# Layer 0 gathers 128 of its 544 tokens as layer 1 does, and the row copies of u move out of the expert stage

### What is the reference?

```python
def peer(h, w_q, sub_k1, sub_k2, emb_u, emb_v):
    x = h.reshape(n, D)                                   # n = 544, D = 1024
    q = _standardize((x @ w_q).reshape(n, 8, 256))
    s1 = jnp.einsum('nhd,kd->nhk', q[..., :128], sub_k1)
    s2 = jnp.einsum('nhd,kd->nhk', q[..., 128:], sub_k2)
    v1, i1 = lax.top_k(s1, 16); v2, i2 = lax.top_k(s2, 16)
    ...                                                   # the 16 best of the 256 sums
    expert = jnp.take_along_axis(cand_i, top_j, axis=-1)  # i1 * 128 + i2
    gate = jax.nn.softmax(top_s, axis=-1)
    act = gelu(jnp.einsum('nd,nhkd->nhk', x, emb_u[expert])) * gate
    return jnp.einsum('nhk,nhkd->nd', act, emb_v[expert])
```

### Which lines change?

Layer 0 uses the same expert stage as layer 1, and the stage that is dense for all tokens goes. Each layer's copy of u by rows is now made in its own stages ahead of the experts: 70 blocks in GLA or MLA and 18 in the close behind it are transposed by VectorE, and 40 in the search by TensorE, with ScalarE copying from PSUM. SyncE queues a block's load when the block two before has been read, and its stores behind that, between the weights that it loads. In GLA of layer 0 the buffers of the blocks lie in the tile x, which is loaded again at the stage's end; elsewhere they lie at the end of the arena. The search holds its queries in three PSUM banks rather than five. The diff, cut to its core:

```diff
+HEAD_TURNS, CLOSE_TURNS = 70, 18
+VEC_TURNS = HEAD_TURNS + CLOSE_TURNS
+PE_TURNS = NK - VEC_TURNS
...
+        class RowsOfU:
+            def __init__(self, l):
+                self.l = l
+                even = lambda n: (n + 1) // 2
+                self.landed = [mark(f"u_turn_in{v}", 16 * NK // 2) for v in range(2)]
+                self.stored = [mark(f"u_stored{v}", self.stores(NK - 2 + v)) for v in range(2)]
+                self.turned, self.seen, self.copied = mark("u_turned", VEC_TURNS), mark("u_turn_ps", 2 * PE_TURNS), mark("u_copied", 2 * PE_TURNS)
+                self.flushed = set()
+            def stores(self, b):
+                by_vector = min(b, VEC_TURNS - 2 + b % 2) // 2 + 1
+                return 64 * by_vector + 16 * (b // 2 + 1 - by_vector)
+            def buffers(self, b):
+                if b < HEAD_TURNS and self.l == 0:
+                    flat = x.rearrange("p t c -> p (t c)")
+                    at = 0
+                else:
+                    flat, at = arena_buf, arena_w - 3 * P - 4 * D
+                return flat[:, at + b % 2 * D:at + (b % 2 + 1) * D], flat[:, at + (2 + b % 2) * D:at + (3 + b % 2) * D]
+            def read(self, e, b):
+                if b < VEC_TURNS:
+                    e.wait_ge(*self.turned(b + 1))
+                else:
+                    e.wait_ge(*self.seen(2 * (b - VEC_TURNS) + 2))
+            def store(self, e, b):
+                v, out = b % 2, self.buffers(b)[1]
+                self.flushed.add(b)
+                if b < VEC_TURNS:
+                    e.wait_ge(*self.turned(b + 1))
+                    to = u_rows.rearrange("(b c n) f -> n c b f", c=STREAM, n=NK)[b]
+                    for q in range(4):
+                        e.dma_start(to[:, :, 2 * P * q:2 * P * (q + 1)],
+                                    out[STREAM * q:STREAM * (q + 1)].rearrange("p (b f) -> p b f", b=4)).then_inc(self.stored[v].sem, 16)
+                else:
+                    e.wait_ge(*self.copied(2 * (b - VEC_TURNS) + 2))
+                    e.dma_start(u_rows.rearrange("(i n) f -> n i f", n=NK)[b], out).then_inc(self.stored[v].sem, 16)
+            def step(self, e, b):
+                if b >= 2:
+                    self.read(e, b - 2)
+                e.dma_start(self.buffers(b)[0], d["peer_uT"][self.l, b]).then_inc(self.landed[b % 2].sem, 16)
+                if b >= 2 and b - 2 not in self.flushed:
+                    self.store(e, b - 2)
+            def steps(self, e, a, b):
+                for n in range(a, b):
+                    self.step(e, n)
+            def flush(self, e, end):
+                for b in (end - 2, end - 1):
+                    self.store(e, b)
+                for b in (end - 2, end - 1):
+                    e.wait_ge(*self.stored[b % 2](self.stores(b)))
+            def turn(self, e, a, b):
+                for n in range(a, b):
+                    v = n % 2
+                    got, out = self.buffers(n)
+                    e.wait_ge(*self.landed[v](16 * (n // 2 + 1)))
+                    if n >= 2:
+                        e.wait_ge(*self.stored[v](self.stores(n - 2)))
+                    e.transpose(out.rearrange("p (b k r) -> p k b r", b=4, k=KC),
+                                got.rearrange("p (k b r) -> p k b r", b=4, k=KC)).then_inc(self.turned.sem, 1)
+            def turn_on_pe(self, e, n, h):
+                m = 2 * (n - VEC_TURNS) + h
+                if h == 0:
+                    e.wait_ge(*self.landed[n % 2](16 * (n // 2 + 1)))
+                if m >= 2:
+                    e.wait_ge(*self.copied(m - 1))
+                for k in range(4):
+                    mm = transpose(e, ps[:, 3 + h, k * P:(k + 1) * P], self.buffers(n)[0][:, (4 * h + k) * P:(4 * h + k + 1) * P])
+                mm.then_inc(self.seen.sem, 1)
+            def copy_on_act(self, e, n, h):
+                m = 2 * (n - VEC_TURNS) + h
+                if h == 0:
+                    e.wait_ge(*self.stored[n % 2](self.stores(n - 2)))
+                e.wait_ge(*self.seen(m + 1))
+                o = self.buffers(n)[1].rearrange("p (a k r) -> p k a r", a=4, k=KC)[:, 4 * h:4 * h + 4]
+                e.activation(o, ps[:, 3 + h, :].rearrange("p (k a r) -> p k a r", k=4, a=4), ACT.Copy).then_inc(self.copied.sem, 1)
...
+                    e.wait_ge(stage_over, 4 * here)
+                    turner.steps(e, HEAD_TURNS, VEC_TURNS)
...
+                    if (l, which) == (0, 0):
+                        e.wait_ge(x_in, 32 * NT)
                     for t, np_ in TILES:
                         residual(t, np_, 0)
+                        turner.turn(e, HEAD_TURNS + 2 * t, HEAD_TURNS + 2 * t + 2)
                 for t, np_ in TILES:
                     if w_o is None:
                         residual(t, np_, 0)
                     residual(t, np_, 1)
+                    if w_o is not None and t < 4:
+                        turner.turn(e, HEAD_TURNS + 2 * t + 10, HEAD_TURNS + 2 * t + 12)
...
-                for s in range(24):
-                    ring.load(e, d["gla_w"][s])
+                def weights(a, b):
+                    for s in range(a, b):
+                        ring.load(e, d["gla_w"][s])
+                weights(0, RING)
+                e.wait_ge(stage_over, 4 * here)
+                for s in range(RING, 2 * RING):
+                    turner.steps(e, 2 * (s - RING), 2 * (s - RING) + 2)
+                    weights(s, s + 1)
+                turner.steps(e, 16, 26)
+                weights(16, 20)
+                turner.steps(e, 26, 36)
+                weights(20, 24)
+                turner.steps(e, 36, HEAD_TURNS)
+                turner.flush(e, HEAD_TURNS)
+                for t, np_ in TILES:
+                    e.dma_start(x[0:np_, t, :], d["x"][t * P:t * P + np_, :]).then_inc(x_in, 16)
...
+                turner.turn(e, 11, 14)
...
+                turner.turn(e, 14, 48)
...
+                for s in range(RING):
                     ring.load(e, d["peer_wq"][l, s])
+                e.wait_ge(stage_over, 4 * (here - 1))
+                for n, (g, t, np_) in enumerate(ITEMS):
+                    for b in turns_of(n):
+                        turner.step(e, b)
+                    if t == NT - 1 and g < 2:
+                        for s in range(RING + 4 * g, RING + 4 * g + 4):
+                            ring.load(e, d["peer_wq"][l, s])
+                for b in (NK - 2, NK - 1):
+                    turner.store(e, b)
...
-                        e.wait_ge(*qn_done(n - NT + 1))
-                    q_rows.tile(e, n % NT, hT, n % NT)
+                    if n >= QBANKS:
+                        e.wait_ge(*qn_done(n - QBANKS + 1))
+                    q_rows.tile(e, n % NT, hT, n % QBANKS)
...
+                    for b in turns_of(n):
+                        for h in range(2):
+                            turner.turn_on_pe(e, b, h)
+                e.wait_ge(*turner.copied(2 * PE_TURNS))
...
+                    for b in turns_of(n):
+                        for h in range(2):
+                            turner.copy_on_act(e, b, h)
...
-            NBLK = DBLK if l in PICKED else N // 32
+            NBLK = DBLK
...
-        def stage_experts(l):
...
-        def stage_experts_picked(l):
+        def stage_experts(l, turner):
...
-                for s in range(9):
-                    src = d["mla_win"][s]
-                    ring.load(e, src if s < 8 else src[:, 0:KC * DR])
+                for s in range(RING):
+                    ring.load(e, d["mla_win"][s])
+                e.wait_ge(stage_over, 4 * here)
+                turner.steps(e, 0, 12)
+                ring.load(e, d["mla_win"][RING][:, 0:KC * DR])
+                turner.steps(e, 12, 22)
...
             def sp2(e):
-                for h in range(MH):
+                def weights(h):
                     if h % 2 == 0:
                         ring.load(e, d["wuq_rope"][h // 2])
                     ring.load(e, d["wuq_nope"][h])
+                for h in range(MH // 2):
+                    weights(h)
+                for h in range(MH):
+                    turner.steps(e, 22 + 6 * h, 28 + 6 * h)
+                    if h < MH // 2:
+                        weights(MH // 2 + h)
+                turner.flush(e, HEAD_TURNS)
...
+                    turner.turn(e, 22 + 6 * h, 26 + 6 * h)
...
+                        if i % 2:
+                            turner.turn(e, 26 + 6 * h + i // 2, 27 + 6 * h + i // 2)
...
+        def peer(l, turner):
+            stages.append(stage_modulate(l, 1))
+            stages.append(stage_search(l, turner))
+            stages.append(stage_gates(l))
+            stages.append(stage_experts(l, turner))
+            stages.append(stage_close(l, 1, yT=Arena(arena_buf, arena_w)(KC, ND)))
         stages.append(stage_ada())
         stages.append(stage_modulate(0, 0))
-        stages.append(stage_gla())
-        stages.append(stage_close(0, 0, w_o="gla_wo"))
-
-        def peer_dense_and_picked(l):
```

(97 more changed lines are left out.)

210 lines of the change are left out of this document (removed).

### What did one profiled run look like?

How to read it: one execution, slowest core, us unless ns; L and a number is a source line. 1 busy time by engine, 2 the same in 40 slices (tenths; PEclk the granted TensorE clock), 3 DMA queues, 4 the chain that set the end, 5 groups by cost and what they waited for, 6 DMA issues and landing times. The chain is left out here.

```text
span 5187.6 us, 73875 instructions
## 1 busy us (share of the span) xinstructions
PE 4551.4 (88%) x25513; PEld 3686.1 (71%) x25513; DVE 2836.3 (55%) x6508; ACT 1449.4 (28%) x2248; POOL 1320.0 (25%) x1177
## 2 busy tenths in 40 slices
PE   8998785759999999999996896888578999999995
PEld 1444332659999999999993562243267999999995
DVE  0104399854444444445443332229996777777776
ACT  0210111863223223223221120011185323232322
POOL 0000112973333333333221000001293222222221
PEclk9998897989999999999998898899799999999997
DMA  9511210346656656656651005621136777777873
GB/s 313 173 61 45 71 33 1 146 182 209 211 173 202 204 175 207 197 175 207 196 169 55 30 1 149 181 73 33 33 146 226 254 246 252 249 256 248 259 242 112
DMA packets 341322, 829.42 MB, mean 160 GB/s; under 512 B 32270, under 2 KB 183839, under 8 KB 337104
## 3 DMA queue, kind: packets, MB, share of 16 engines
q1 hardware_dynamic: 230882, 544.51, 31.4%
q0 software_dynamic: 49744, 184.42, 11.6%
q10 hardware_dynamic: 60592, 99.23, 5.2%
HBM read 689.92 MB, written 138.11 MB: 160 GB/s over the span
## 5 line engine op out<-in xcount | busy, mean ns | idle before, releaser
L1378 PE MATMUL ps<-h_parts,u_parts 128*128 128x272 f32 x6144 | 792.1, 290 | 49.4 <-POOL u_parts L1328 49.4
L1378 PEld LDWEIGHTS ps<-h_parts,u_parts 128*128 128x128 f32 x6144 | 782.2, 190 | 56.4 <-issue 52.0
L1393 PE MATMUL ps<-a_parts,v_parts 128*128 128x272 f32 x6144 | 777.1, 288 | 3.0 <-issue 3.0
L1393 PEld LDWEIGHTS ps<-a_parts,v_parts 128*128 128x128 f32 x6144 | 773.7, 189 | 3.2 <-issue 3.2
L269 PE MATMUL ps<-ring,hT 128*128 128x512 f32 (+1 forms) x1440 | 654.5, 613 | 10.4 <-DMA arena<-in_peer_keyT 7.5
L1587 PE MATMUL ps<-h_parts_d,u_parts_d 128*128 128x416 f32 x3072 | 595.1, 352 | 12.2 <-issue 6.6
L1587 PEld LDWEIGHTS ps<-h_parts_d,u_parts_d 128*128 128x128 f32 x3072 | 573.6, 188 | 28.8 <-ACT arena L1642 15.3
L269 PEld LDWEIGHTS ps<-ring,hT 128*128 128x128 f32 (+1 forms) x1440 | 255.9, 181 | 380.6 <-issue 376.4
L1606 PE MATMUL ps<-a_parts_d,v_parts_d 128*128 128x416 f32 x2304 | 440.9, 351 | 3.2 <-DVE arena L1771 3.2
L1606 PEld LDWEIGHTS ps<-a_parts_d,v_parts_d 128*128 128x128 f32 x2304 | 430.7, 188 | 8.2 <-DVE arena L1771 4.2
L1494 DVE TENSOR_TENSOR arena<-arena,ps 128x544 f32<-128x544 f32 x256 | 184.6, 721 | 460.3 <-PE ps L1393 460.3
(11 more groups left out here) (286 smaller groups left out, 5774.9 us busy)
## 6 DMA issues: line engine op xcount, KB each, us to landing
ring<-in_peer_uT SPq DMA_DIRECT2D x256, 512.0 KB, 5.9
ring<-in_peer_v SPq DMA_DIRECT2D x256, 512.0 KB, 6.5
hT<-in_peer_uT SPq DMA_DIRECT2D x128, 512.0 KB, 5.5
u_rows<-hT SPq DMA_DIRECT2D x512, 128.0 KB, 4.4
gates_dense<-arena ACTq DMA_DIRECT2D x30, 2048.0 KB, 6.3
ring<-in_ada_w SPq DMA_DIRECT2D x96, 512.0 KB, 4.7
arena<-gates_dense POOLq DMA_DIRECT2D x32, 1088.0 KB, 7.9
arena<-gates_dense ACTq DMA_DIRECT2D x32, 832.0 KB
```

The lines of the kernel that those rows point to most:

```text
L1378: mm = e.matmul(ps[:, 2 * (tt % 2) + h, 0:HALF], w[:, m], hR[:, v, k, c], start=(k == 0 and n == 0), stop=(k == KC - 1 and n == 2))
L1393: mm = e.matmul(ps[:, 4 + 2 * (m % 2) + h, 0:HALF], w[:, rows], aR[:, v, tt, c], start=(tt == 0 and n == 0), stop=(tt == TPG - 1 and n == 2))
```

### How fast was the old version?

| | before |
|---|---|
| time, median of 3 runs | 5184.32 us (5183.09 to 5194.13) |
| profiled execution, its own time | 5189.34 us |
| its span in the trace | 5187.6 us |
| TensorE matmuls, busy | 4551.4 us (88%) |
| VectorE, busy | 2836.3 us (55%) |
| ScalarE, busy | 1449.4 us (28%) |
| GpSimd, busy | 1320.0 us (25%) |
| DMA, mean over the span | 160 GB/s |
| granted TensorE clock, mean | 0.945 |

### What did the forecast say?

The prediction took the expert stages to be bound by TensorE. Savings of 450 us less 155 us paid back gave about 295 us less than 5184; it predicted 4880 us, range 4790 to 4970, with chance 0.96 of faster.

### Faster or slower?

Change in run time: -5.9%.

The changed kernel takes 4880.23 us (median of 4 runs, 4875.29 to 4885.25); beside it the kernel before took 5186.0 us. The ratio is 0.9408, 95% interval 0.9392 to 0.9425: 5.9% faster, or about 306 us. The profiled execution of the changed kernel has a span of 4883.4 us at a mean granted clock of 0.933 (before 5187.6 us, 0.945).

The account below looks back on a forecast made before the run.

Parts of the forecast that it names:

- some 400 us: Layer 0's expert stage: shrinks by about the difference of the two layers' windows, at 416 columns and not 544.
- four fewer gate blocks: Layer 0's gates stage: 13 blocks in place of 17, at 12.8 us of GpSimd each, save about 50 us.
- 155 us forecast: Whole kernel: the sum paid back for the row copy of u and the gathers' start-up, against 450 us saved.
- GLA, flush and second load of x: GLA of layer 0 and its end: most but not all of the copy fits; +50 us.
- MLA: Attention stage: most but not all of the copy fits its 280 us window; +30 us.
- the two closes with a projection: The two projections that carry 18 blocks of the copy each: +45 us together.
- the two searches: Searches: 40 blocks each on TensorE and ScalarE, added beside VectorE, which sets the pace; +20 us for both.
- start-up of the gathers: Start-up for the gathers: some 10 us added.
- 245 to 295 us: GLA or attention: time for 70 blocks of the copy, against windows of 232 and 280 us.
- The prediction's pace: Copy loop: load and transpose pairs turn round in some 7 us; 3.5 us a block at best, about 4.2 sharing queues.
- The strongest way to slower: 176 blocks outside the searches, no overlap: some 2000 us against about 700 of room, over 6000 us; slower had chance 0.03.

### Why was the prediction right?

**The main cause: the dense expert stage of layer 0 got narrower, and TensorE sets its pace.** The prediction took the difference of the two expert stages already in the trace, "some 400 us", and added 50 us for four fewer gate blocks. The two windows that it gave, 1638 and 1200 us, differ by 438 us; TensorE's busy times in them (1567.15 and 1174.53) differ by 393, which is nearer its 400 and nearer the outcome, but it did not say that it went by them. Measured by stages, layer 0's experts with their close fell from 1635.7 to 1247.7 us and the gates from 228.8 to 173.8 us: 443 us for 450. Without any copy of u in either, the old and the new kernel take 5196.92 and 4763.05 us, 434 us apart; in the traces of those two, these stages alone differ by 439 us. The mechanism is columns: 12288 matmuls of 272 columns (544 tokens in two halves) were busy for 1569.2 us in the kernel before; the new kernel has 12288 of 416 columns for two layers, busy for 1190.9 + 880.4 + 303.4 = 2374.7 us, or 1187 us a layer. 1569.2 x 416/544 would be 1200 us. TensorE's idle time in the stage hardly changed (41 and 38 us), so the gain is the shorter work and not a wait that went away. The gather of the other 128 tokens added VectorE work (874 us busy in the new stage, 757 in the old, of which 158 were the copy), and VectorE stayed under TensorE's 1180 of 1218 us.

**Moving the copy away gave almost nothing.** The prediction booked no gain for it; the old stage was busy on TensorE for 1565 of 1606 us. The kernel before with its copy taken out ran at 1.0013 (1.0003 to 1.0022) of its time, and its dense products took 1579.4 us for 1586.5. The copy cost 7 us there at most, and far more in its new places; it moved because each layer's expert stage now gathers from its own copy, and layer 0's has to be ready before that stage begins.

**The price of the copy in its new places: 155 us forecast, about 140 us by stages before and after, 120 us by removal.** With the whole copy taken out of the changed kernel it took 4763.05 us (0.9177 for 0.9408). The terms, the last column from the profiled executions of the changed kernel with and without its copy (125.5 us apart):

| term | forecast | before and after | with and without copy |
|---|---|---|---|
| GLA, flush and second load of x | +50 | +65 | +62 |
| MLA | +30 | +34 | +35 |
| the two closes with a projection | +45 | +28 | +27 |
| the two searches | +20 | +7 | +5 |
| start-up of the gathers | +10 | none seen | none seen |
| paged part of MLA | 0 | +9.5 | -5 |

The total is right by terms that err in both directions, up to 18 us each, and that they cancel is luck.

So is part of the +50 for GLA. The prediction set the 70 blocks, at 3.5 to 4.2 us each, to 245 to 295 us, against a window of 232 us. Both sides were too small: GLA lasted 348 us in the kernel before (193 to 541 us), and in the changed one the 70 blocks took 388 us, from 202.9 to 590.7 us. Only the 34 blocks in the middle kept to 4.2 us; the 14 ahead of them took 7.0 us each and the 22 behind them 6.8 us, since VectorE does those between pieces of its own work. In MLA, which began at 2780 us in the kernel before and not at 2880, the 70 blocks took 360 us.

Where GLA's 62 us lie is seen beside the kernel without a copy. The weights' products begin 10 us later. Behind them TensorE waits 13.8 us (1.4 without the copy) until VectorE has come out of its 34 transposes; then the part up to the close's first instruction is 29 us longer, with 22 transposes in line and a last wait for VectorE of 19.8 us (7.7); and the close's weights land 11 us late. The prediction had named the last of these, the weights queued behind the copy, the flush and the load of x on SyncE. What it left out is the order on VectorE: it counted VectorE's busy time (60 of 232 us), not that a transpose that waits for its store holds up the work behind it that TensorE needs.

```profile
589.47 1.25 DVE L357 STREAM_TRANSPOSE x<-x 128x1024 f32<-128x1024 f32 x1 [4.80 <-DMA u_rows<-x]
```

```profile
PE ps L779 <- DVE arena L935: 13.8, 1, 13.8
```

```profile
PE ps L245 <- DVE arena L968: 19.8, 1, 19.8
...
PE ps L266 <- DMA ring<-in_gla_wo: 11.2, 1, 11.2
```

(first a row of VectorE's timeline: start, length, instruction, then the idle time before it and what ended it; then TensorE's wait in GLA's window, line 935 being VectorE's first work behind the 34 transposes; then two waits of the close's window, L968 being VectorE's last instruction of GLA.) The closes were over-sized: 18 blocks cost 13 to 14 us each time, and 4 us with the stores left out. The searches were over-sized: they are VectorE's (251 of 292 us busy), and the 40 blocks that TensorE and ScalarE turn cost 2 to 3.5 us a search. The start-up term was not there: from its first to its last dense product layer 0's stage takes 1184.7 us, where layer 1's took 1184.0 us in the kernel before. The paged part does not belong to the copy: its length was 276.7 us in the changed kernel without any copy and 277.2 us in the old kernel without its copy, and 262.4 us in the old kernel's profile.

**What makes the copy cost: the block's loop of load, transpose and store with two buffers.** The prediction's pace was 3.5 us a block at best and 4.2 us, an estimate, with loads and stores sharing the queues. In the middle of GLA, where VectorE turns 34 blocks in one run, the pace was 4.2 us a block, with the DMA engines 0.90 busy. With the stores left out the kernel took 4796.48 us, with VectorE's transposes cut to a 32nd 4830.73 us, with a third buffer for transposed blocks in GLA 4858.11 us, and with one store of whole rows for four of quarter rows 4856.61 us, each against 4880; the pace was 2.8, 3.8, 3.6 and 4.1 us. The stores, their traffic and the wait for them together, are thus the largest part (87 of 120 us), VectorE's own time the next (53 us), and the two overlap. In GLA the stores are 39 us (414.4 for 375.6 us), and a third buffer, which leaves the traffic as it is, gives back 20 of them; whether the other 19 are traffic is not shown. That the engines were 0.90 busy did not mean that bandwidth was the limit: with the third buffer they moved 307 GB/s in place of 275 and GLA was 20 us shorter, and with short transposes they moved 302 GB/s. Whether the loads would bind next was not tried; VectorE waited for them for 119 us in that kernel.

**The strongest way to slower,** load, transpose and store of a block not overlapping at all (11.1 us a block), did not come: the pace was 4.2 us.

### What carries over to other kernels?

Where a stage is busy on one engine for 97% of its time, as here, its length went with the work on that engine, and a sister stage of the new shape in the same trace gave the price (TensorE was busy 393 us less in it, and layer 0's stage with its close became 388 us shorter); compare busy times, or windows cut at the same instructions. Work in the shadow of such a stage cost 7 us at most; moved to stages with waits, the same work for two layers cost 120 us. Price it there by loop time (load, compute, store, over the number of buffers) against the room of each stage, its borders read from the trace, and look at the order on the engine that does it: a piece that waits holds up what stands behind it. Then add what queues behind its last store. A DMA share of 0.9 is no proof of a bandwidth limit until a deeper buffer has been tried.

### What did the runs show of the hardware that was not expected?

TensorE's granted clock fell with the stalls that the copy brought, for the same matmuls: in GLA from a mean of 0.91 to 0.85 of full speed (2.4 GHz), and its 1074 matmuls were busy for 334.8 us where 1078 had been for 321.0. The windows of the last part of GLA are 0.69 after and 0.76 before. Without a copy the changed kernel's GLA has 0.90 and 324.0 us, so some 11 to 14 of the 62 to 65 us that GLA grew are slower matmuls. The Trainium skill, page "TensorE: Matmul & The Clock Gate", "Part 1: The HAM clock gate", says that the throttled state is the default and activity releases it; the trace agrees, with 1.00 in the stretch of the weights' products (300 to 430 us) and 0.69 in the stretch of short products with waits.

```profile
193.00:440.00 247.00, 228.92 (x714) 123.31 (x712) 81.70 (x109) 54.37 (x67) 3.45 (x5) 0.95 0.78 246
440.00:590.00 150.00, 105.92 (x360) 57.09 (x360) 92.81 (x218) 5.12 (x9) 6.33 (x7) 0.69 0.63 199
```

The paged part of MLA, untouched by the change, took between 262 and 277 us in eight profiles; a difference of 15 us there can't be put down to an edit.
